# Dividing the prompt's softmax weights in place before attention, instead of spreading inverses by a matmul

### What does this kernel compute?

```python
def gqa_attend(q, k_sel, v_sel, valid):
    b, t = q.shape[0], q.shape[1]
    qg = q.reshape(b, t, N_KV_HEADS, GROUP, HEAD_DIM).astype(jnp.float32)
    s = jnp.einsum('btngd,btknd->btngk', qg, k_sel.astype(jnp.float32)) * (HEAD_DIM ** -0.5)
    s = jnp.where(valid[:, :, None, None, :], s, -jnp.inf)
    p = jax.nn.softmax(s, axis=-1)
    o = jnp.einsum('btngk,btknd->btngd', p, v_sel.astype(jnp.float32))
    return o.reshape(b, t, ATTN_DIM).astype(q.dtype)
```

### Which lines change?

A new event, "pn", comes first in a unit's next step. In it VectorE waits for the exponential, takes the inverse of the sum and multiplies the exponentials by it where they lie; the transposes wait for that. The matmul with V reads all 128 columns (both key-value heads) and writes all 128 rows of a quarter of the PSUM bank, of which only the unit's 64 rows are copied out, now after every unit. The scaled identity on ScalarE, the matmul with ones and the division of pairs are gone.

```diff
@@ -192,7 +192,7 @@
             elif now and now[1] == 4 and now[0] + 1 in blocks:
                 groups.append([("qb", now[0] + 1)])
             for i in range(max(len(qk), len(tr), 1)):
-                groups.append(qk[i:i + 1] + (pv if i == 0 else []) + tr[i:i + 1])
+                groups.append(([("pn", *one)] if i == 0 and one else []) + qk[i:i + 1] + (pv if i == 0 else []) + tr[i:i + 1])
         return groups
 
     def samples(self):
@@ -429,9 +429,7 @@
             else:
                 add(kind, *e[1:])
                 if kind == "pv":
-                    add("dg", *e[1:])
-                    if e[2] % 2 == 1:
-                        add("o", *e[1:])
+                    add("o", *e[1:])
 
 
 def program(nc, t_in, t_out, x_spill, idx_flat):
@@ -461,7 +459,6 @@
         iw = at("iw", [128, 9, 4], f32, 4416)
         bits = at("bits", [128, 32], i32, 4576)
         wgt = at("wgt", [128, 2, 128], f32, 4704)
-        dg = at("dg", [128, 2, 128], f32, 4704)
         rstd = at("rstd", [128, 3, 2, 4], f32, 5728)
         small, small_i = at("small", [128, 64], f32, 5824), at("small_i", [128, 9], i32, 6080)
         carry = small[:, 0:8].rearrange("p (a b) -> p a b", b=2)
@@ -546,7 +543,6 @@
         q_at = (XNA + 8192, XNB + 16384)
         qb_hi = [[at(f"qb_hi{g}{s}", [128, 4, 128], f32r, q_at[g] + 4096 * s) for s in range(2)] for g in range(2)]
         qb_lo = [[at(f"qb_lo{g}{s}", [128, 4, 128], f32r, q_at[g] + 4096 * s + 2048) for s in range(2)] for g in range(2)]
-        inv = [at("inv_a", [128, 128], f32, XNA + 16384), at("inv_b", [128, 128], f32, XNB + 24576)]
 
 
         above = at("above", [128, HW], bf16, XNA + 6144)
@@ -608,8 +604,8 @@
         top_step, smask_ready = sem("top_step"), sem("smask_ready")
         s_cand_ready, s_signs_added, b_cand_ready, b_signs_added = sem("s_cand_ready"), sem("s_signs_added"), sem("b_cand_ready"), sem("b_signs_added")
         q_hi_done, q_ready, qs_step, qs_ready = sem("q_hi_done"), sem("q_ready"), sem("qs_step"), sem("qs_ready")
-        qk_done, smax_done, max_step, nb_done, exp_done, ri_done, dg_done = sem("qk_done"), sem("smax_done"), sem("max_step"), sem("nb_done"), sem("exp_done"), sem("ri_done"), sem("dg_done")
-        tr_done, pt_done, pv_done, inv_done, o_done = sem("tr_done"), sem("pt_done"), sem("pv_done"), sem("inv_done"), sem("o_done")
+        qk_done, smax_done, max_step, nb_done, exp_done, ri_done = sem("qk_done"), sem("smax_done"), sem("max_step"), sem("nb_done"), sem("exp_done"), sem("ri_done")
+        weights_done, tr_done, pt_done, pv_done, o_done = sem("weights_done"), sem("tr_done"), sem("pt_done"), sem("pv_done"), sem("o_done")
         kv_loaded = [sem(f"kv_loaded{s}") for s in range(K_RING)]
         K_hi_done, K_ready, s_mm, s_evac, s_step, s_nbias, s_exp = sem("K_hi_done"), sem("K_ready"), sem("s_mm"), sem("s_evac"), sem("s_step"), sem("s_nbias"), sem("s_exp")
         s_tr, s_pt, s_pv, s_ov, s_lowest, s_weight = sem("s_tr"), sem("s_pt"), sem("s_pv"), sem("s_ov"), sem("s_lowest"), sem("s_weight")
@@ -1041,11 +1037,6 @@
             def transposed(b, r, i):
                 g = group(b)
                 o, k = page_groups(b)[i]
-                if i == 0:
-                    u = n("pv", b, r)
-                    act.wait_ge(ri_done, u)
-                    wait(act, pv_done, u - 2)
-                    A(dg[:, r % 2, :], ident[:, 0, :], ACT.Copy, scale=ri[:, r % 2:r % 2 + 1]).then_inc(dg_done, 1)
                 act.wait_ge(tr_done, n("ptr", b, r, i))
                 wait(act, pv_done, n("pv", b, r) - 2)
                 A(PT[g][r % 2][:, o:o + k, :].rearrange("p a b -> p (a b)"), ps[:, 6, 0:128 * k], ACT.Copy).then_inc(pt_done, 1)
@@ -1506,24 +1497,17 @@
                     top = mxr[:, s:s + 1]
                 v.tensor_scalar(nb[:, s:s + 1], top, -0.125, None, ALU.mult).then_inc(nb_done, 1)
 
-            def inverse(b, r, i):
-                if i:
-                    return
-                s, u = r % 2, n("pv", b, r)
-                dve.wait_ge(exp_done, u)
-                wait(dve, dg_done, u - 2)
-                v.reciprocal(ri[:, s:s + 1], rs[:, s:s + 1]).then_inc(ri_done, 1)
+            def normalise(b, r):
+                g, s, k = group(b), r % 2, 128 * (b + 1)
+                dve.wait_ge(exp_done, n("pn", b, r))
+                step(v.reciprocal(ri[:, s:s + 1], rs[:, s:s + 1]), ri_done)
+                v.tensor_scalar(Sx[g][s][:, 0:k], Sx[g][s][:, 0:k], ri[:, s:s + 1], None, ALU.mult).then_inc(weights_done, 1)
 
             def attended(b, r):
-                if r % 2 == 0:
-                    return
-                g, q, at_ = group(b), n("o", b, r), lcol(b)
-                o = 256 * ((r // 2) % 2)
+                g, at_, (rows, tile) = group(b), lcol(b), q_rows(r)
+                o = 128 * (r % 4)
                 dve.wait_ge(pv_done, n("pv", b, r))
-                wait(dve, o_done, q - 1)
-                v.tensor_copy(inv[g][:, :], ps[:, 7, o + 128:o + 256]).then_inc(inv_done, 1)
-                dve.wait_ge(inv_done, q)
-                v.tensor_tensor(attn[g][:, r // 2, at_:at_ + 128], ps[:, 7, o:o + 128], inv[g][:, :], ALU.mult).then_inc(o_done, 1)
+                v.tensor_copy(attn[g][rows, tile, at_:at_ + 128], ps[rows, 7, o:o + 128]).then_inc(o_done, 1)
 
             def sample_logits(ch, i):
                 q = n("kq", ch, i)
@@ -1578,7 +1562,7 @@
 
             does = {"begin": begin, "sq": square, "sums": sums, "diag": diagonals, "scale": scale, "p": product, "d": add,
                     "iw": head_weights, "prep": prepare, "wm": head_matrix, "isc": index_scores, "bt": threshold_bit,
-                    "exact": exact_level, "room": places_left, "ties": number_ties, "pick": choose, "st": sample_bit, "sties": sample_choice, "qk": logits, "ptr": inverse,
+                    "exact": exact_level, "room": places_left, "ties": number_ties, "pick": choose, "st": sample_bit, "sties": sample_choice, "qk": logits, "pn": normalise,
                     "pv": attended, "kq": sample_logits, "smax": sample_max, "ov": sample_part, "vw": sample_lowest, "vf": sample_shares, "vo": sample_out, "mix": mix}
             for e in events:
                 if e[0] in does:
@@ -1787,26 +1771,23 @@
                         pe.wait_ge(s_o, 4)
                     else:
                         pe.wait_ge(xnf_done, n("scale", 2, 1, KT - 1))
-                pe.wait_ge(exp_done, n("pv", b, r))
+                pe.wait_ge(weights_done, n("pn", b, r))
                 wait(pe, pt_done, q - 1)
                 for j in range(k):
                     last = transpose(ps[:, 6, 128 * j:128 * j + 128], Sx[g][r % 2][:, 128 * (o + j):128 * (o + j) + 128], ident[:, 0, :])
                 last.then_inc(tr_done, 1)
 
             def attend(b, r):
-                g, (rows, tile) = group(b), q_rows(r)
+                g, o = group(b), 128 * (r % 4)
                 if r == 0 and b == 0:
                     pe.wait_ge(si_evac, 9)
                 if r == 0 and b == 4:
                     pe.wait_ge(rms_done, n("sums", 2, 1))
                 pe.wait_ge(pt_done, n("ptr", b, r, len(page_groups(b)) - 1))
-                if r % 2 == 0:
-                    wait(pe, o_done, n("o", b, r + 1) - 1)
-                c0 = 256 * (tile % 2)
+                wait(pe, o_done, n("o", b, r) - 1)
                 for j in range(b + 1):
-                    mm(ps[rows, 7, c0:c0 + 128], V[:, j, rows], PT[g][r % 2][:, j, :], start=j == 0, stop=j == b)
-                pe.wait_ge(dg_done, n("dg", b, r))
-                mm(ps[rows, 7, c0 + 128:c0 + 256], ones[:, 0:64], dg[:, r % 2, :], start=True, stop=True).then_inc(pv_done, 1)
+                    last = mm(ps[:, 7, o:o + 128], V[:, j, :], PT[g][r % 2][:, j, :], start=j == 0, stop=j == b)
+                last.then_inc(pv_done, 1)
 
             def sample_qk(ch, i):
                 (p, cc), q = divmod(ch, 4), n("kq", ch, i)
```

### What did one profiled run look like?

How to read it: one execution, slowest core, us unless ns; L and a number is a source line. 1 busy time by engine, 2 the same in 40 slices (tenths; PEclk the granted TensorE clock), 3 DMA queues, 4 the chain that set the end, 5 groups by cost and what they waited for, 6 DMA issues and landing times.

```text
span 2748.0 us, 40635 instructions
## 1 busy us (share of the span) xinstructions
PE 2554.6 (93%) x15166; PEld 2233.7 (81%) x15166; DVE 1214.8 (44%) x3074; ACT 1112.5 (40%) x1833; POOL 1006.6 (37%) x527
## 2 busy tenths in 40 slices
PE   6999999999779988999989988898999999999997
PEld 6999998879657777867876887787889888878787
DVE  4232224628654344443545666565333234322344
ACT  4222223635424343345544544664443233322332
POOL 5333433324434444322542332221224354454340
PEclk9999999999889999999999999999999999999998
DMA  5323323332234454211322221111113222232222
GB/s 173 97 92 106 113 87 111 124 127 95 90 96 145 128 154 136 87 47 54 127 75 73 78 78 47 47 55 39 47 47 115 78 94 90 100 107 94 91 71 73
DMA packets 157030, 253.34 MB, mean 92 GB/s; under 512 B 15009, under 2 KB 101282, under 8 KB 156834
## 3 DMA queue, kind: packets, MB, share of 16 engines
q1 hardware_dynamic: 154144, 247.02, 27.7%
q10 hardware_dynamic: 2690, 3.72, 0.4%
HBM read 240.34 MB, written 18.73 MB: 94 GB/s over the span
## 4 chain that ended last, share of the span: by engine, by line
PE 73%; DVE 11%; ACT 7%; issue 4%; POOL 3%; DVEq 1%; DMA 1%; ACTq 0%; SPq 0%
PE ps L1594 22%; PE ps L1596 21%; PE ps L1595 21%; PE ps L1807 2%; PE ps L1863 2%; POOL w_lo L789 1%; PE ps L1793 1%; PE ps L1729 1%; DVE ps L1159 1%; ACT w_hi L890 1%; DVE ha_lo L1161 1%; POOL kv_kr L839 1%; ACT ha_hi L940 1%; DVE s_hits L1419 1%; DVE xa L1250 1%
## 5 line engine op out<-in xcount | busy, mean ns | idle before, releaser
L789 POOL TENSOR_TENSOR w_lo<-raw,w_hi 128x1024 fp32r<-128x1024 f32 x250 | 599.5, 2400 | 833.2 <-ACT w_hi L890 832.9
L1594 PE MATMUL ps<-xna_hi,w_hi 128*128 128x288 f32 x2000 | 606.6, 303 | 14.1 <-POOL xna_lo L795 7.3
L1595 PE MATMUL ps<-xna_lo,w_hi 128*128 128x288 f32 x2000 | 596.1, 298 | 0.0
L1596 PE MATMUL ps<-xna_hi,w_lo 128*128 128x288 f32 x2000 | 595.6, 298 | 0.0
L789 POOL TENSOR_TENSOR d_lo<-raw,d_hi 128x1024 fp32r<-128x1024 f32 x90 | 214.9, 2388 | 653.0 <-ACT d_hi L890 653.0
L1594 PE MATMUL ps<-xnb_hi,w_hi 128*128 128x512 f32 x1000 | 406.5, 406 | 0.0
L1594 PEld LDWEIGHTS ps<-xna_hi,w_hi 128*128 128x128 f32 x2000 | 382.6, 191 | 27.8 <-issue 17.6
L1596 PE MATMUL ps<-xnb_hi,w_lo 128*128 128x512 f32 x1000 | 394.5, 394 | 0.0
L1595 PE MATMUL ps<-xnb_lo,w_hi 128*128 128x512 f32 x1000 | 393.9, 394 | 0.0
L1595 PEld LDWEIGHTS ps<-xna_lo,w_hi 128*128 128x128 f32 x2000 | 382.4, 191 | 0.2
L1596 PEld LDWEIGHTS ps<-xna_hi,w_lo 128*128 128x128 f32 x2000 | 381.9, 191 | 0.0
(11 more groups left out here) (331 smaller groups left out, 4101.1 us busy)
## 6 DMA issues: line engine op xcount, KB each, us to landing
raw<-in_w_gu SPq DMA_DIRECT2D x176, 512.0 KB, 3.5
raw<-in_w_d SPq DMA_DIRECT2D x88, 512.0 KB, 3.5
raw<-in_w_ring SPq DMA_DIRECT2D x74, 512.0 KB, 3.5
pages<-in_vk_pages SPq DMA_DIRECT2D x256, 128.0 KB, 2.6
idx_flat<-in_idx_pages SPq DMA_DIRECT2D x256, 32.0 KB, 2.4
idxp<-idx_flat SPq DMA_DIRECT2D x8, 1024.0 KB, 6.7
x_spill<-xa SPq DMA_DIRECT2D x1, 2304.0 KB, 8.9
xa<-x_spill SPq DMA_DIRECT2D x4, 576.0 KB, 6.0
```

Of the source, the lines that this page charges most:

```text
L789: g_.tensor_tensor(lo[slot][:, :, :], raw[l % 2][:, :, :], hi[slot][:, :, :].bitcast(f32), ALU.subtract).then_inc(lo_done, 1)
L1594: mm(out, shi, mhi, start=first, stop=False)
L1595: mm(out, shi, mlo, start=False, stop=False)
L1596: return mm(out, slo, mhi, start=False, stop=last)
```

### What were the times without the change?

| what | value |
|---|---|
| median of 3 runs | 2749.54 us (2747.8 to 2750.54) |
| span of the profiled execution | 2748.0 us |
| TensorE matmul busy (PE) | 2554.6 us, 93% |
| TensorE weight load busy (PEld) | 2233.7 us, 81% |
| VectorE busy (DVE) | 1214.8 us, 44% |
| ScalarE busy (ACT) | 1112.5 us, 40% |
| GpSimd busy (POOL) | 1006.6 us, 37% |

### What happened to the run time?

The edit hardly moved the run time (+0.43%).

The changed kernel took 2762.55 us (2760.17 to 2763.74, four runs) against 2750.04 us on the same chip: a ratio of 1.0043, 95% interval 1.0029 to 1.0056. It is slower by about 12 us, where 20 us less were forecast. The profiled execution has a span of 2758.3 us, 10.3 us over that of before.

The account below looks back on a forecast made before the run. TensorE, working in order, was taken to set the time in both prompt attention stretches. 2749.5 us less about 20 for the spreading matmul, stalls and shortened waits cancelling, gave 2729.5 us, between 2714 and 2742; chance of faster 0.86.

Parts of the forecast that it names:

- The saving: TensorE's queue in the prompt's attention: taking the spreading matmul away frees 0.31 us a unit, 19.8 us over 64 units.
- V with 128 columns: TensorE's matmul with V: costs nothing, since instruction count and the 128 moving columns stay.
- one copy a unit in place of two operations a pair: VectorE: the copies of every unit weigh what copy and product of every pair did.
- so it is mostly hidden: VectorE between exponential and transposes: inverse and product end about 1247.1 in the sampled unit, before its transposes at 1249.30.
- some 4 us: Taken off the saving for units stalled by a late exponential and for logits waiting longer for VectorE.
- shorter waits elsewhere cancel the rest: A few microseconds of the shortened waits were put on again, cancelling the some 4 us taken off.
- those for the copies: TensorE's waits for ScalarE's copies of the transposes: no longer held behind the inverse, at most 10.6 us come back.
- those for the logits: Logits' waits for VectorE, 21.3 us: VectorE, held at a late exponential, lengthens some of them.
- priced at 0.5 us: VectorE's added multiplication of 128 to 1024 columns: about 0.5 us a unit, 32 us in all.
- The strongest way to a slower kernel: Exponentials late in every unit: TensorE pays about 0.7 us in all 64, 45 us against 20 saved, giving 2775 us.

### Why was the prediction wrong?

**The saving was right.** The forecast took 0.31 us from each of 64 units for the spreading matmul, 19.8 us. In undisturbed units of block 2 the step from one to the next is shorter by just that (3.29 us against 3.60 us), and with the division left out, and all else of the change kept, the kernel took 0.9940 of the time before (0.9924 to 0.9957). V with 128 columns, and one copy a unit in place of two operations a pair, cost nothing that undoes it, as forecast.

**The step that failed is "so it is mostly hidden", with its price of some 4 us.** It said that the division on VectorE ends before TensorE's transposes need it, and that shorter waits elsewhere cancel the rest. It was read off one unit of block 2, where the division was to be ready 2.2 us before its transposes, and there it is still 1.80 us early after the change. But TensorE waited for the division 15 times, 27.4 us in all and up to 4.7 us at once. Older waits fell by 12.9 us: those for the copies from 10.6 to 5.7 us, those for the logits from 21.3 to 13.3 us, where the forecast had them grow. So the term is 14.5 us net, not about zero; all idle time of TensorE grew by 12.2 us. Two things were left out of the forecast:

- *The place in VectorE's queue.* Before, the transposes needed the exponential alone. Now they need an instruction that VectorE reaches in order. In 14 of the 15 waits it began the inverse 1.0 to 13.5 us after the exponential's sum was there. Beside blocks 4 and 5 the search that chooses the keys of blocks 6 and 7 runs on that queue. In one such unit the exponential was over at 1717.93 us and the inverse began at 1722.97, behind a choice that had waited 2.50 us for ScalarE and a pass of 1.15 us. With each bit of the search behind its unit the kernel took 0.9992 of the time before, 14 us less than with the change alone; with no division the same move brought only 0.11%, within its uncertainty. That move took only 2.8 us off the waits, though, and 2.8 us off the lengthening that the next point tells of, so it does not show the place in the queue alone at work.
- *The multiplication's length beside GpSimd.* It was priced at 0.5 us, which fits the undisturbed ones. It took 0.55 us for 640 columns alone, and 2.38 us where GpSimd had begun a subtraction 0.30 us earlier; nine of 64 were lengthened by more than 0.1 us, by 9.0 us together. Its share of the 27.4 us of waits is not separated: with a form of multiplication that also adds up its results, is not lengthened, but takes 52.0 us in all in place of 42.2 us, the transposes waited 27.5 us. The Trainium skill, on its page "SBUF — State Buffer", section "Who interferes with whom", has the rule: a tensor-by-scalar operation without an accumulator can enter a mode that needs the port pair shared with GpSimd, and whoever comes second is blocked until the other is done. The trace agrees: the 2.38 us end 0.34 us after the subtraction, and the form that also adds up its results, which has an accumulator, took the same time within 6 ns in all instances of a width. That 0.34 us is less than the 0.55 us of the multiplication alone; why is not shown.

**What the forecast had no term for: the clock.** TensorE's granted clock in the part with the search fell from 0.97 to 0.90 of 2.4 GHz; over the span, time at 1.2 GHz grew from 154 to 193 us. At half speed, 39 us more cost up to 19.5 us. Less 19.8 us, plus 12.2 us of idle time, plus up to 19.5 us for the clock make up to 11.9 us more; the profiled executions differ by 10.3 us.

**The main cause of the outcome** is the division on VectorE between the exponential and the transposes: without it the change is 0.6% faster, with it 0.43% slower, so it costs 28 us. The runs split that only in part. A form of multiplication that GpSimd does not lengthen cost 0.15% when nobody waited for it, within its uncertainty, and 0.91% when the transposes waited (0.9940, 0.9955 and 1.0031 of the time before), so the wait is enough without the lengthening. It comes with VectorE's own wait for the exponential, which no run separates from it. The form used cost 0.63% when nobody waited for it and 1.03% when the transposes did, so without the wait its meeting with GpSimd is enough to cost most of the saving; with the wait the two forms differ by 0.12%, within the uncertainty.

The profiles show the wait and the form apart in the part of the second attention stretch that has the search beside it (1700 to 1890 us). TensorE's busy time there follows the wait: 163.00 us and 163.35 us in the two forms when the transposes wait, 169.89 us and 169.25 us when nobody waits, 170.61 us with no division; over the whole execution its idle time is 10 to 14 us longer with the wait than without it. Its clock follows the form: 0.90 with and without the wait in the form used, 0.94 and 0.95 in the form that is not lengthened, 0.97 with no division. This is no rule: in the first stretch (1165 to 1315 us) the clock was 0.98 in both forms with the wait and 0.94 in both without it, and each is a single profile. What brought the clock down is open. Nor do waits of nearly the same sum settle it: from 1700 to 1895 us the division that nobody waited for had 20.1 us of listed TensorE waits at a clock of 0.90, and no division 19.7 us at 0.97.

The strongest way to a slower kernel that the forecast named, late exponentials that make all 64 units pay 0.7 us, is not what happened: in 14 of the 15 waits VectorE came late, not the exponential, and a few units paid several us each.

### What carries over to other kernels?

An instruction that moves from a side path into the chain between two engines has to be priced where its engine is most crowded, not in a typical unit: look up what stands ahead of it in that queue in every stretch, and what another engine does to its length. On a TensorE that is nearly always busy, read the granted clock beside the waits: here 12.2 us more idle time came with 39 us more at 1.2 GHz, though the runs do not show that the one brought the other. A small matmul that keeps the chain free of another engine can be cheaper than its removal, as here.

### What did the runs show of the hardware?

V's weight load got longer with its 128 columns, the matmul hardly. Tile view of V, before (duration in ns, min/median/max):

```profile
L1807 PEld LDWEIGHTS ps<-PT_b,V x416: 132/137/231, 1684.6 to 2071.4; 128*64 128x64 f32 x139
L1807 PE MATMUL ps<-PT_b,V x416: 272/273/421, 1684.6 to 2071.5; 128*64 128x128 f32 x139
```

After:

```profile
L1789 PEld LDWEIGHTS ps<-PT_b,V x416: 186/192/338, 1684.2 to 2081.8; 128*128 128x128 f32 x139
L1789 PE MATMUL ps<-PT_b,V x416: 271/275/583, 1684.2 to 2081.9; 128*128 128x128 f32 x139
```

The load's median rose from 137 to 192 ns, though the weights of the transposes, also 128 columns wide, load in 141 ns. Most of it stays hidden: six instructions with V took 0.94 us in place of 0.87 us, and a unit was still shorter by 0.31 us.

A copy of 64 partitions by 128 columns from PSUM took VectorE 288 ns after the change, and one of 128 partitions 292 ns before it: half the rows saved 4 ns.

The clock also varies where nothing was changed. The first transpose of the prompt came at 1168.6 us before, at 1169.5 us after, and at 1179.9 us with the division left out, with the same instructions ahead of it on TensorE; from 1000 to 1150 us the clock was 0.99, 0.99 and 0.92. With the division left out and the search behind the units it came at 1180.0 us, so this may not be chance; the cause is open. A single profile's span can be off by 10 us for that reason; the comparisons of times here rest on the ratios.
